# Splitting pooling sums at column 640, one wait ahead of grouped weight loads, and routing pieces of nine

## What was changed

It does four things. The pooling additions are divided at column 640 and no longer at 1024, and GpSimd's part no longer names the input buffers `xt` that share memory with `ptmp`; a `hold` for GpSimd and VectorE ahead of the first chain stands in for that. The gate weight loads and the branch weight loads no longer name the buffers that they overlay; one `hold` of GpSimd ahead of each group does. Before, the first load of a group became the last writer of those buffers, and the second, naming them too, waited for it to land. The loads of expert weights 2 and 3 on SyncE are treated alike. The routing's first half is taken in nines and no longer in sixes.

```diff
+        CUT3 = 640
...
-                    out=dst[:, k:1024], in0=cur[:, k:1024], in1=cur[:, 0:1024 - k], op=ALU.add),
-                    reads=curb, writes=[B('ptmp', pi), B('xt', 2 + pi)])
+                    out=dst[:, k:CUT3], in0=cur[:, k:CUT3], in1=cur[:, 0:CUT3 - k], op=ALU.add),
+                    reads=curb, writes=[B('ptmp', pi)])
                 pg.op('dve', lambda e, dst=dst, cur=cur, k=k: e.tensor_tensor(
-                    out=dst[:, 1024:T], in0=cur[:, 1024:T], in1=cur[:, 1024 - k:T - k], op=ALU.add),
+                    out=dst[:, CUT3:T], in0=cur[:, CUT3:T], in1=cur[:, CUT3 - k:T - k], op=ALU.add),
...
+        pg.hold(('pool', 'dve'), [B('xt', 2), B('xt', 3)])
         p3_chain(3)
...
-        def load_wg(grp, w=()):
+        def load_wg(grp):
             s_ = grp % 2
-            pg.dma('pool', wgA2[s_], win_p[:, :, 1448 + 256 * grp:1448 + 256 * (grp + 1)], writes=[B('wgA', s_)] + list(w))
-            pg.dma('pool', wgP2[s_], win_p[:, :, 2472 + 256 * grp:2472 + 256 * (grp + 1)], writes=[B('wgP', s_)] + list(w))
+            pg.dma('pool', wgA2[s_], win_p[:, :, 1448 + 256 * grp:1448 + 256 * (grp + 1)], writes=[B('wgA', s_)])
+            pg.dma('pool', wgP2[s_], win_p[:, :, 2472 + 256 * grp:2472 + 256 * (grp + 1)], writes=[B('wgP', s_)])
...
             if p == NT - 3:
-                load_wg(0, [B('iqT_all', g_, b_) for g_ in range(3) for b_ in range(4)] + ikb)
-                load_wg(1, [B('iqT_all', g_, b_) for g_ in range(3) for b_ in range(4)] + ikb)
+                pg.hold(('pool',), [B('iqT_all', g_, b_) for g_ in range(3) for b_ in range(4)] + ikb)
+                load_wg(0)
+                load_wg(1)
             if p == NT - 2:
-                pg.dma('pool', w_ba, wba_d.rearrange("(m p) n -> p m n", p=128),
-                       writes=[B('w_ba')] + [B('score', 2, c) for c in range(5)])
-                pg.dma('pool', w_bp, wbp_d.rearrange("(m p) n -> p m n", p=128),
-                       writes=[B('w_bp')] + [B('score', 2, c) for c in range(5)])
+                pg.hold(('pool',), [B('score', 2, c) for c in range(5)])
+                pg.dma('pool', w_ba, wba_d.rearrange("(m p) n -> p m n", p=128), writes=[B('w_ba')])
+                pg.dma('pool', w_bp, wbp_d.rearrange("(m p) n -> p m n", p=128), writes=[B('w_bp')])
...
-                   writes=[B('wgu', s)] + ([B('w_out')] if x_ == 2 else RTMP if x_ == 3 else []))
+                   writes=[B('wgu', s)])
...
-                   writes=[B('wdn', s)] + ([B('w_out')] if x_ == 2 else RTMP if x_ == 3 else []))
+                   writes=[B('wdn', s)])
...
-                    for _ in range(6):
+                    for _ in range(9):
                         if first_half:
                             first_half.pop(0)()
+            pg.hold(('sp',), [B('w_out')])
             load_w(2)
...
         if run_tail:
+            pg.hold(('sp',), RTMP)
             load_w(3)
```

More of the change, by code:

```diff
@@ L649, in p3_chain @@
                 pg.op('pool', lambda e, dst=dst, cur=cur, k=k: e.tensor_tensor(
-                    out=dst[:, k:1024], in0=cur[:, k:1024], in1=cur[:, 0:1024 - k], op=ALU.add),
-                    reads=curb, writes=[B('ptmp', pi), B('xt', 2 + pi)])
+                    out=dst[:, k:CUT3], in0=cur[:, k:CUT3], in1=cur[:, 0:CUT3 - k], op=ALU.add),
+                    reads=curb, writes=[B('ptmp', pi)])
                 pg.op('dve', lambda e, dst=dst, cur=cur, k=k: e.tensor_tensor(
-                    out=dst[:, 1024:T], in0=cur[:, 1024:T], in1=cur[:, 1024 - k:T - k], op=ALU.add),
+                    out=dst[:, CUT3:T], in0=cur[:, CUT3:T], in1=cur[:, CUT3 - k:T - k], op=ALU.add),
                     reads=curb, writes=[B('ptmp', pi, 'hi')])
                 pg.op('pool', lambda e, dst=dst, cur=cur, k=k: e.tensor_copy(out=dst[:, 0:k], in_=cur[:, 0:k]),
-                      reads=curb, writes=[B('ptmp', pi, 'head'), B('xt', 2 + pi)])
+                      reads=curb, writes=[B('ptmp', pi, 'head')])
                 cur = dst
```

## The program it belongs to

```python
u = rmsnorm(h)
q, c, iq, ik, iw, pv, gates = split(u @ w_in)
attn = sparse_attention(q_abs(q), iq, iw, c, ik)          # top 256 keys of each query
for g, w in enumerate((2, 4, 8, 16)):                     # pooling: 128 channels a group
    d[g] = trailing_mean(pv[:, g], w) - pv[:, g]
pool = einsum(d, w_pool) * pool_scale
merged = sig(gA) * (attn @ w_branch_attn) + sig(gB) * (pool @ w_branch_pool)
h = h + merged @ w_out
h = h + moe(rmsnorm(h))        # best group of 4, best 2 of its 8 experts
out = rmsnorm(h)[:, 16:]       # the 16 meta tokens are dropped
```

## Baseline

| quantity | value |
|---|---|
| time, median of 3 runs | 1430.08 us (1427.72 to 1451.39) |
| profiled execution: its own time, its span | 1432.54 us, 1430.8 us (core 7) |
| spans of the 8 cores | 1389.3 to 1430.8 us |
| busy share PE, DVE, ACT, POOL | 74%, 62%, 52%, 22% |
| chain of work that ended last, by engine | PE 41%, DVE 22%, issue 12%, DMA 9%, ACT 7%, POOL 3% |
| of that chain, loads from `w_in` | 3% |
| mean of one L1089 / L1071 attention matmul | 391 / 393 ns |

### One profiled run, no edit

The page is one execution under the profiler, slowest core; times in us unless marked ns, Lnnn a source line. Parts: engine busy times, 40 slices in busy tenths (PEclk is TensorE's granted clock), DMA queues, the critical chain, the costliest instruction groups (busy, mean ns, idle before and its releaser), DMA issues.

```text
span 1430.8 us, 23023 instructions; the slowest of 8 cores (1389.3 to 1430.8 us)
## 1 busy us (share of the span) xinstructions
PE 1052.0 (74%) x6606; PEld 541.9 (38%) x6606; DVE 891.0 (62%) x1821; ACT 740.6 (52%) x1382; POOL 321.8 (22%) x318
## 2 busy tenths in 40 slices
PE   1996677778778889999857999989457677778100
PEld 1652233333323334444433444445244444445000
DVE  3656799999999999999821334446632222223495
ACT  4834566768767878888743222246313332323242
POOL 1046302221201212222221000012123333332122
PEclk9998578989999999999988999999769898899655
DMA  9502914547466667988576320046238788887695
GB/s 193 126 1 38 113 21 74 89 60 107 75 93 97 78 91 103 115 106 113 80 101 130 50 28 3 1 148 221 81 118 266 240 279 270 265 288 242 218 322 203
DMA packets 72197, 187.63 MB, mean 131 GB/s; under 512 B 16712, under 2 KB 28488, under 8 KB 65920
## 3 DMA queue, kind: packets, MB, share of 16 engines
q0 software_dynamic: 49184, 87.41, 36.6%
q1 hardware_dynamic: 18272, 86.05, 19.5%
q10 hardware_dynamic: 4608, 12.58, 2.2%
HBM read 223.07 MB, written 88.08 MB: 217 GB/s over the span
## 4 chain that ended last, share of the span: by engine, by line
PE 41%; DVE 22%; issue 12%; DMA 9%; ACT 7%; another core or an unknown queue 3%; POOL 3%; DVEq 0%; ACTq 0%; SPq 0%; POOLq 0%
DVE R L1012 12%; PE ps L1265 8%; PE ps L1660 5%; PE ps L1684 5%; DMA R<-y_rows 4%; DMA R<-w_in 3%; PE ps L627 2%; PE ps L1249 2%; PE ps L1257 2%; PE ps L1089 2%; PE ps L1071 2%; PE ps L874 2%; PE ps L1072 2%; PE ps L1090 2%
## 5 line engine op out<-in xcount | busy, mean ns | idle before, releaser
L1012 DVE TENSOR_SCALAR_CACHE_REDUCE R<-R 128x272 bf16<-128x272 f32 (+14 forms) x240 | 342.1, 1425 | 11.8 <-DVE R L1023 1.0
L1075 ACT ACTIVATE R<-ps,R 128x512 bf16<-128x512 f32 x304 | 209.5, 692 | 69.4 <-PE ps L1072 61.8
L864 ACT ACTIVATE R<-ps 128x400 bf16<-128x400 f32 (+14 forms) x352 | 159.7, 514 | 54.0 <-PE ps L859 47.6
L1089 PE MATMUL ps<-R 128*128 128x512 bf16 x304 | 119.0, 391 | 33.4 <-ACT R L1097 31.6
L1101 POOL TENSOR_TENSOR R<-R 128x512 bf16<-128x512 f32 x32 | 40.6, 1270 | 451.9 <-ACT R L1099 375.1
L1071 PE MATMUL ps<-R 128*128 128x512 bf16 x304 | 119.4, 393 | 7.7 <-DVE R L1018 3.8
L874 PE MATMUL ps<-R 128*128 128x400 bf16 (+14 forms) x352 | 104.5, 374 | 27.5 <-POOL R L847 18.1
L1072 PE MATMUL ps<-R 128*128 128x512 bf16 x304 | 119.0, 391 | 0.0
L1090 PE MATMUL ps<-R 128*128 128x512 bf16 x304 | 118.9, 391 | 0.0
L1265 PE MATMUL ps<-R 128*128 128x512 bf16 x512 | 116.4, 380 | 0.0
L1660 PE MATMUL ps<-R 128*128 128x192 bf16 x1024 | 94.4, 253 | 6.6 <-issue 6.6
(11 more groups left out here) (215 smaller groups left out, 1911.2 us busy)
## 6 DMA issues: line engine op xcount, KB each, us to landing
R<-expert_bf SPq DMA_DIRECT2D x32, 1024.0 KB
R<-x SPq DMA_DIRECT2D x32, 512.0 KB
expert_bf<-w_eg POOLq DMA_DIRECT2D x32, 512.0 KB
expert_bf<-w_eu POOLq DMA_DIRECT2D x32, 512.0 KB
expert_bf<-w_ed POOLq DMA_DIRECT2D x32, 512.0 KB
R<-expert_bf SPq DMA_DIRECT2D x32, 512.0 KB
R<-y_rows SPq DMA_DIRECT2D x16, 1024.0 KB
out<-R ACTq DMA_DIRECT2D x16, 512.0 KB, 11.5
```

The lines of the kernel that those rows point to most:

```text
L864: pg.op('act', lambda e, bx=bx, ri=ri: e.activation(out=rbuf[ri][:, 0:n], in_=banks[bx][:, 0:n], func=AF.Relu), reads=[PB[bx]], writes=[B( ...
L1012: pg.op('dve', lambda e: e.tensor_scalar(out=junkbf[:, 0:S], in0=sc[:, 0:S], scalar1=mids[:, n_ - 1:n_], scalar2=None, op0=ALU.is_ge, op1= ...
L1075: pg.op('act', lambda e: e.activation(out=pT[pi], in_=banks[bl][:, 0:512], func=AF.Exp, scale=ATTN_SCALE, bias=negsh[:, par:par + 1]), rea ...
L1089: e.matmul(banks[bO][:, 0:512], lhsT=ckeys[:, i, 0:128], rhs=pT[pi], start=first, stop=last_)
```

## Expected

GpSimd's load waits, idling TensorE at the attention's end, and the pooling sums were put on the path that sets the end. 18 + 2.5 = about 20 us of 1430 gave a likeliest 1410 us, range 1401 to 1422.

## Measured

Change in run time: -1.2%.

The changed kernel takes 1410.4 us (median of 4 runs, 1428.9 us before); the ratio is 0.988, 95% interval 0.984 to 0.992. Runs in a slower state (here one of the changed kernel, 1501.98 us, with a granted clock of 0.79 to 0.81 on the cores of one die) are left out of the ratio. The profiled execution took 1409.46 us, with a span of 1407.7 us on its slowest core, which is now core 0 and not core 7.

The account below looks back on a forecast made before the run.

Parts of the forecast that it names:

- the largest term: End of the attention stage: GpSimd's load waits and TensorE's two stops go, 15.8 + 4 - 2 = about 18 us gained.
- The pooling: Pooling sums: GpSimd and VectorE take turns at memory, only their summed time counts; ten additions give 2 to 3 us.
- The nines: Routing in nines: small vector steps move into the join loop, where VectorE is nearly as tightly needed; counted as nothing.
- The freed loads of experts 2 and 3: Expert weight loads no longer chained: counted as nothing, since these weights are wanted late.
- The way to a slower end: Competing loads land the last branch weights after attention, the barrier waits, denser vector steps stretch the join: 1436 us.

## Looking back

### Why the prediction was right, and where it was not

**The main cause.** The time fell because two stops of TensorE at the end of the attention stage went. GpSimd's queue had been held while one weight load waited for the one before it to land, and the multiplications that the attention needs stood behind those loads. With the kernel before and only these waits changed, the attention stage (the median of the cores) went from 626.1 to 610.8 us and the kernel from 1429.2 to 1411.0 us. With the changed kernel and only these waits put back, the stage returned to 625.6 us and the kernel to 1426.2 us. With the loads still chained, but the multiplications of the last three tiles moved to VectorE, the stops vanished although GpSimd still waited 7.33 and 17.26 us, and the stage took 616.7 us.

**The size of that term.** It was put at 18 us: two stops of 7.4 and 8.4 us, less 2 us of ordinary hand-over, and 4 us for slow matmuls behind the stops. On core 7, from which those rows came, the stretch from the first gate load to the first merge matmul fell by just that, from 60.6 to 42.8 us. Its clock bears out the last part: the granted clock was 1.00 in the 18.5 us up to 725.2, and 0.66 in the 7.4 us behind, a mix of 1.2 and 2.4 GHz in which the 7.4 us stop ends and the slow matmuls run; with the change the 18 us from 704 to 722 on core 0 were granted 1.00, and the matmuls behind the hand-overs took 0.38 us. But core 7 stopped longer than most. Over the eight cores the two stops add up to between 11.7 and 19.9 us, with a median of 14.2 us, and the same stretch fell from 58.8 to 43.3 us in the median, 15.5 us. A stop whose length is a load's landing differs from core to core, and one core's row was taken for all.

**The pooling.** The forecast was 2 to 3 us from ten additions, since GpSimd and VectorE seemed to take turns, so that only the sum of their times counts; 3.1 us were measured (53.6 to 50.5 us). In the two experiments that keep the new division the stage took 52.0 and 51.4 us, and in the two that keep the old one 54.0 us, so between kernels the gain lies anywhere from 1.6 to 3.5 us. Turns are borne out both ways. Before, GpSimd's addition of 1,023 columns takes 1.89 us with none of VectorE's beside it. Begun 0.1 us behind one of VectorE's, it takes 2.88 us, and VectorE keeps its 1.24 us. Begun 0.03 us ahead of one, GpSimd keeps its 1.89 us, and VectorE's takes 2.96 us. The Trainium skill, in "GPSIMD Engine Reference", section "1. Specifications", says that GpSimd's SBUF interfaces are shared with VectorE and contended by VectorE instructions with two SBUF inputs. The trace agrees, by the numbers just given. The size is right too: from the start of VectorE's addition to the end of GpSimd's, a pair took 2.98 us before (94.56 to 97.54 us) and 2.74 us after (92.82 to 95.56 us), and these 0.24 us are what the forecast put on one addition, 0.7 less 0.45. Two things it left out. VectorE's first addition has no addition of GpSimd's beside it and only grows, from 1.24 to 1.64 us. And from one addition to the next it is 0.42 us less (3.41 to 2.99 us): the other 0.2 us seem to come from the write to the input buffer that GpSimd's additions no longer name, since before, the small copy behind each addition started 0.14 us after its end (94.66 + 2.88 to 97.68), and now it starts as the addition ends. That share was read from the traces and not tried alone.

**The routing.** The nines were counted as nothing; they cost about 1.5 us up to the last row pick (111.6 us, and 110.0 us with sixes put back alone). The forecast saw that VectorE is needed in the join loop, but not that the routing's rank matmuls move up in TensorE's queue too. With sixes the first of them waits 3.9 to 4.2 us for VectorE with one join's matmuls held behind it, with nines 5.4 us with two. Up to the first expert matmul the whole change loses 2.5 us, and sixes put back alone bring 0.7 us of it back. The freed loads of experts 2 and 3, also counted as nothing, are the other change in that stretch; they were not tried alone, and where the rest of the loss comes from stays open.

**The way to a slower end.** It was said that the last branch weights might land after the attention was done. They did, on core 0, by 4.4 us, but the loads still landed soon enough that this gave back little: the other cores, bar core 6 with 3.8 us, had no wait of over 2 us there.

**The sum.** Forecast 18 + 2.5 = 20 us, measured 18.5 us in the whole time; the median core shows 15.0 + 3.1 - 2.5 = 15.6 us before the experts. The 3 us between lie in an expert stage that takes 235 to 268 us in one and the same kernel, and are not explained by the change. That the whole came within 2 us of the forecast is in part luck: the largest term was put 3 us too high and the loss of 2.5 us behind the join was not foreseen, and these 3 us made up for about half of that.

### What to carry to other kernels

A load issued from an engine that also computes costs more than its issue when it has to wait: all that stands behind it in that queue waits too, so look for compute behind a waiting load, and for dependencies that one load hands to the next only because both overlay the same old buffer. One wait ahead of the group frees them all. Price such a stop over all cores, not by the slowest core's row; and when small work is moved up into a loop, follow it into every queue that it enters.

### What the runs showed of the hardware

The DMA engines are nearly the next limit at the end of the attention stage. With the loads issued together, their busy share on core 0 was 1.00 from 704 to 722 us and 0.90 from 722 to 750 us (0.72 and 0.85 on the same core before), and the second branch load took 25.5 us from issue to landing, where it took 7.8 us issued alone (746.84 to 754.68 with the multiplications on VectorE). On the slowest core the merge already waits 4.4 us for that load, so there TensorE's own queue is no longer all that counts; on six of the eight cores the wait is under 2 us.

Of an addition on GpSimd and one on VectorE that overlap, the one that starts first keeps its own time and the other is held up: 2.88 and not 1.89 us for GpSimd, 2.96 and not 1.24 us for VectorE.
